# RWKV-7 chunk stage of a one-core decoder step: setup of the next two chunks moved into the levels of the triangular inverse, and the chunk recurrence regrouped

## The diff under test

The stage is written as a pipeline over the super-steps, with two buffers for `AL`, `DD`, `EE`, `AM`, `BK` and `PV` (the second ones in dead parts of `A`).

- Only super-step 0 has a setup of its own. In the others it is cut into five pieces, one put on TensorE in the middle of each level of the super-step before: between the level's first products (old L712) and its second ones (old L718, L719). The order is `RKAP`-`RB` products, `AM` products of one chunk, of the other, `BK` transposes, `PV` transposes. The transposes of `DD` are put into the second chunk of the super-step before. All pieces use `ps[3]`.
- The copy into `AL` goes from VectorE to ScalarE; `DD` is made by GpSimd (by VectorE in super-step 0).
- `OO` and its masking are gone: the level's first products take `AL` itself, and VectorE masks the result as it takes it from PSUM into `GG` (`masked_g`), where ScalarE copied it. The masks of levels 1 to 5 are transposed for that.
- VectorE updates `EE` before `DD`, and the second half's `DD` only after the next level's first mask.
- In the chunks the alternating matmuls of `Q` and of `y` (16 each) become groups of eight with like shapes. The part of `Q` that needs no state is issued ahead (`value_part`), all `Q` is copied in one VectorE instruction, the state update takes two, and `PV` two on ScalarE. `EE` times `Q` runs with `hh` as the outer loop.

The lines removed stand in the kernel above; those added, cut to the core:

```diff
+        q_bank, z_bank, y_bank = ps[0][:, 0:256], ps[3][:, 512:768], ps[3][:, 0:256]
...
+        AM_HOME = lambda s, cc: ps[1 + cc] if s == 0 else ps[3]
+        BK_HOME = lambda s: ps[0] if s == 0 else ps[3]
...
+                pool_step.on(pool.memset(u_sb[:, 0:2048], 0.0))
+                for n in range(2):
+                    pool_step.on(pool.memset(PV_AT[n][0:64, :], 0.0))
+                pool.wait_ge(loaded.sem, loaded.count)
+                pool.wait_ge(pool_step.sem, pool_step.count)
+                for s in range(1, 4):
+                    w(pool, "al_read", s + 1)
+                    S(pool.tensor_tensor(DDs[s % 2], ALs[s % 2], spread(level(0), 8, 1), ALU.mult))
+                    g["d_ready"].on(pool.tensor_tensor(DDs[s % 2], spread(ident, 8, 1), DDs[s % 2], ALU.subtract))
...
+                def value_part(c):
+                    s, cc = c // 2, c % 2
+                    for t in range(4):
+                        for hh in range(2):
+                            mm = pe.matmul(of_head(q_bank, hh, t), AMs[s % 2][:, cc, hh, t, 64:P], PVs[s % 2][:, hh, cc, t, :],
+                                           start=t == 0, stop=c == 0, skip_group_check=True)
+                    if c == 0:
+                        g["q_mm"].on(mm)
...
+                            if l:
+                                w(pe, "ee_up", nth(s, l - 1, cc))
+                            else:
+                                w(pe, "e_read", s + 1)
+                                if s == 0:
+                                    w(pe, "bk_read", 1)
+                            for n in range(4 * cc, 4 * cc + 4):
+                                mm = pe.matmul(ps[0][:, n * P:(n + 1) * P], AL[:, n, :], EE[:, n, :], start=True, stop=True)
+                            g["g_mm"].on(mm)
+                        if nxt < 4:
                             if l == 0:
+                                if s:
+                                    w(pe, "y_read", 2 * s)
+                                    w(pe, "z_read", 2 * s)
+                                else:
+                                    w(pe, "v_read", 1)
+                                products_ab(nxt)
+                            elif l == 1:
+                                w(pe, "al_read", nxt + 1)
+                                products_am(nxt, 0)
+                            elif l == 2:
+                                w(pe, "am_read", 2 * nxt + 1)
+                                products_am(nxt, 1)
+                            elif l == 3:
+                                w(pe, "am_read", 2 * nxt + 2)
+                                token_major(nxt, BK_HOME(nxt), RB, "bk_mm")
                             else:
+                                w(pe, "bk_read", nxt + 1)
+                                token_major(nxt, ps[3], RKAP, "v_mm")
...
+                        if l == 4:
+                            if s == 0:
+                                w(pe, "v_read", 1)
+                            value_part(2 * s)
                     for cc in range(2):
                         c = 2 * s + cc
                         z = Zs[(c + 1) % 2]
+                        if c:
+                            w(pe, "z_read", c)
+                            for t in range(4):
                                 for hh in range(2):
+                                    mm = pe.matmul(of_head(q_bank, hh, t), rk(t, c, RKAP, hh), z[64 * hh:64 * hh + 64, t, :],
+                                                   start=False, stop=True, skip_group_check=True)
                             g["q_mm"].on(mm)
+                            w(pe, "y_read", c)
+                            if cc == 0 and nxt < 4:
+                                w(pe, "v_read", nxt + 1)
+                            for t in range(4):
                                 for hh in range(2):
+                                    pe.matmul(of_head(y_bank, hh, t), z[64 * hh:64 * hh + 64, t, :], rk(t, c, RR, hh),
+                                              start=t == 0, stop=False, skip_group_check=True)
+                        w(pe, "q_read", c + 1)
+                        w(pe, "ee_up", 10 * s + 10)
+                        for hh in range(2):
+                            j = 64 * hh
+                            for t in range(4):
+                                mm = pe.matmul(ps[1][0:64, 512 * hh + 64 * t:512 * hh + 64 * t + 64],
+                                               EE[j:j + 64, 4 * cc + t, j:j + 64], Qs[j:j + 64, t, :], start=True, stop=True)
                             g["p_mm"].on(mm)
+                        if cc == 0:
+                            value_part(c + 1)
+                        elif nxt < 4:
+                            transpose_d(nxt)
+                        if c == 0:
+                            w(pe, "v_read", 2)
+                        w(pe, "p_read", 2 * c + 2)
                         for t in range(4):
                             for hh in range(2):
+                                mm = pe.matmul(of_head(z_bank, hh, t), BK[:, hh, cc, t, :], PV[:, hh, cc, t, :],
+                                               start=True, stop=True)
+                        g["z_mm"].on(mm)
+                        for t in range(4):
+                            for hh in range(2):
+                                mm = pe.matmul(of_head(y_bank, hh, t), PV[:, hh, cc, t, :], AM[:, cc, hh, t, 0:64],
+                                               start=c == 0, stop=True, skip_group_check=True)
                         g["y_mm"].on(mm)
...
+                    if s < 3:
+                        keep_al(s + 1)
+                        keep_bk(s + 1)
+                        keep_v(s + 1)
                     for cc in range(2):
                         c = 2 * s + cc
+                        for hh in range(2):
+                            w(act, "p_mm", 2 * c + hh + 1)
+                            g["p_read"].on(act.activation(PVs[s % 2][0:64, hh, cc], four(ps[1][0:64, 512 * hh:512 * hh + 256]), ACT.Copy))
+                        if cc and s < 3:
+                            keep_e(s + 1)
...
+                def masked_g(s, l, cc):
+                    n = slice(4 * cc, 4 * cc + 4)
+                    w(dve, "g_mm", nth(s, l, cc))
+                    S(dve.tensor_tensor(GG[:, n], pairs(ps[0][:, 512 * cc:512 * cc + 512]), spread(level(l + 1), 4, 1),
+                                        ALU.mult), g["g_read"])
+
+                def update_e(s, l, cc):
+                    n = slice(4 * cc, 4 * cc + 4)
+                    w(dve, "eg_mm", nth(s, l, cc))
+                    S(dve.tensor_tensor(EEs[s % 2][:, n], EEs[s % 2][:, n], pairs(ps[2][:, 512 * cc:512 * cc + 512]),
+                                        ALU.subtract), g["ee_up"])
...
+                        masked_g(s, l, 0)
+                        if l:
+                            update_d(s, l - 1, 1)
+                        masked_g(s, l, 1)
+                        if l in (1, 2) and s < 3:
+                            keep_am(s + 1, l - 1)
+                        update_e(s, l, 0)
+                        if l < 4:
+                            update_d(s, l, 0)
+                        update_e(s, l, 1)
...
+        lower = (ti // (2 * m) == si // (2 * m)) & ((ti // m) % 2 == 1) & ((si // m) % 2 == 0)
+        levels.append((lower.T if l else lower).astype(np.float32))
```

More of the change, by code:

```diff
@@ new lines, in _ @@
+                products_ab(0)
+                for cc in range(2):
+                    products_am(0, cc)
+                token_major(0, BK_HOME(0), RB, "bk_mm")
+                w(pe, "al_read", 1)
+                token_major(0, ps[3], RKAP, "v_mm")
+                w(pe, "am_read", 2)
+                transpose_d(0)
+                for s in range(4):
+                    AL, DD, EE = ALs[s % 2], DDs[s % 2], EEs[s % 2]
+                    AM, BK, PV = AMs[s % 2], BKs[s % 2], PVs[s % 2]
+                    nxt = s + 1
@@ new lines, in _ @@
+                dve.wait_ge(loaded.sem, loaded.count)
+                w(dve, "al_read", 1)
+                S(dve.tensor_tensor(DDs[0], ALs[0], spread(level(0), 8, 1), ALU.mult))
+                g["d_ready"].on(dve.tensor_tensor(DDs[0], spread(ident, 8, 1), DDs[0], ALU.subtract))
+                for cc in range(2):
+                    keep_am(0, cc)
+                for s in range(4):
+                    for l in range(5):
+                        masked_g(s, l, 0)
[8 more added lines that the diff above has]
+                        update_e(s, l, 1)
@@ L831, in _ @@
                         dc = dec[:, :, c].unsqueeze(2).broadcast_to([P, 4, 64])
-                        for half in range(2):
-                            tt = slice(2 * half, 2 * half + 2)
-                            w(dve, "q_mm", 2 * c + half + 1)
-                            S(dve.tensor_copy(Qs[:, tt], qz(half)), g["q_read"])
-                        for half in range(2):
```

(17 more changed lines are left out.)

201 lines of the change are left out of this document (62 added, 139 removed).

## The computation

```
S_t = S_(t-1) diag(w_t) - (S_(t-1) kap_t) b_t^T + v_t k_t^T
y_t = S_t r_t
```

## The kernel as it stood

| | us |
|---|---|
| median of 3 runs (lowest, highest) | 2452.95 (2451.09, 2455.77) |
| profiled execution, its own time | 2449.99 |
| span of its trace | 2448.2 |
| mean granted TensorE clock | 0.908 of full |
| the chunk stage, in the span | 219.5 to 506.5 |

### One profiled run, no edit

One profiled execution on the slowest core, in us unless ns is written; L12 is line 12 of the kernel. 1 busy time (PEld: TensorE's weight loads), 2 busy tenths in 40 slices (PEclk: granted clock), 3 DMA queues, 4 the chain that ended last, 5 costly groups with the idle time before them and its releaser, 6 DMA issues. The chain is left out here.

```text
span 2448.2 us, 32373 instructions
## 1 busy us (share of the span) xinstructions
PE 2186.0 (89%) x13264; PEld 1915.7 (78%) x13264; DVE 655.8 (27%) x1044; ACT 364.5 (15%) x678; POOL 161.0 (7%) x178
## 2 busy tenths in 40 slices
PE   6997889877899999999899877868999999999667
PEld 5876777746788888887688655758999999999656
DVE  4286332353200000003531376240000000000053
ACT  1552111110000000001122111011111111111011
POOL 0011101141300000000000200020000000000010
PEclk9998877778999999999999866968999999999878
DMA  4211000011742222222222210016777788877520
GB/s 149 69 52 43 1 1 1 1 36 47 289 177 72 73 80 84 82 65 67 82 78 69 84 52 20 18 70 227 263 255 262 262 275 277 270 252 261 196 96 35
DMA packets 74179, 293.39 MB, mean 120 GB/s; under 512 B 8577, under 2 KB 9729, under 8 KB 72817
## 3 DMA queue, kind: packets, MB, share of 16 engines
q1 hardware_dynamic: 63504, 254.95, 31.1%
q0 software_dynamic: 8256, 29.64, 3.2%
q10 hardware_dynamic: 2336, 7.62, 0.9%
HBM read 254.87 MB, written 37.31 MB: 119 GB/s over the span
## 5 line engine op out<-in xcount | busy, mean ns | idle before, releaser
L193 PE MATMUL ps<-normed,ring 128*128 128x260 f32 (+1 forms) x3424 | 765.0, 386 | 16.7 <-DVE normed L236 16.7
L193 PEld LDWEIGHTS ps<-normed,ring 128*128 128x128 f32 (+1 forms) x3424 | 653.9, 191 | 124.3 <-issue 22.7
L2170 PE MATMUL ps<-proj,ring 128*128 128x144 f32 x3168 | 392.6, 287 | 6.3 <-DMA ring<-in_w_moe_gu 6.3
L2170 PEld LDWEIGHTS ps<-proj,ring 128*128 128x128 f32 x3168 | 390.7, 191 | 6.8 <-issue 6.7
L2186 PE MATMUL ps<-wide,ring 128*128 128x144 f32 x1584 | 202.8, 288 | 0.0
L2186 PEld LDWEIGHTS ps<-wide,ring 128*128 128x128 f32 x1584 | 196.0, 190 | 0.9
L193 PE MATMUL ps<-proj,ring 128*128 128x260 f32 x640 | 151.5, 398 | 18.2 <-PEq L873 8.4
L193 PEld LDWEIGHTS ps<-proj,ring 128*128 128x128 f32 x640 | 127.1, 199 | 40.7 <-issue 14.0
L193 PE MATMUL ps<-wide,ring 128*128 128x260 f32 x704 | 154.6, 383 | 0.9 <-DVE wide L1182 0.9
L193 PEld LDWEIGHTS ps<-wide,ring 128*128 128x128 f32 x704 | 133.9, 190 | 21.5 <-DVE wide L1182 1.3
L2234 DVE TENSOR_TENSOR wide<-temps,ps 128x144 f32<-128x144 f32 x99 | 30.2, 305 | 397.9 <-PE ps L2170 397.9
(11 more groups left out here) (449 smaller groups left out, 1881.0 us busy)
## 6 DMA issues: line engine op xcount, KB each, us to landing
ring<-in_w_moe_gu SPq DMA_DIRECT2D x198, 512.0 KB, 4.4
ring<-in_w_moe_dn SPq DMA_DIRECT2D x72, 704.0 KB, 5.7
ring<-in_w_gu SPq DMA_DIRECT2D x44, 512.0 KB, 3.5
ring<-in_w_in_cd SPq DMA_DIRECT2D x25, 512.0 KB, 3.5
ring<-in_w_in_ab SPq DMA_DIRECT2D x22, 512.0 KB, 3.5
ring<-in_w_dn SPq DMA_DIRECT2D x16, 704.0 KB, 4.0
ring<-in_w_ple SPq DMA_DIRECT2D x16, 640.0 KB, 3.9
x_slots<-zeros POOLq DMA_DIRECT2D x19, 512.0 KB, 21.1
```

The source lines that it names most:

```text
L193: mm = pe.matmul(dst[0:width, a:a + HALF], slab[:, k * width:(k + 1) * width], x[:, a:a + HALF], start=first and k == 0, stop=last and k = ...
L2170: mm = pe.matmul(hid_psum(m, s), slot(Q_MOE + 2 * m + s)[:, f * P:(f + 1) * P], XG[:, f * W:(f + 1) * W], start=f == 0, stop=f == KD - 1)
```

## Timing with the edit

Faster: a run takes 4.6% less time than it did.

The changed kernel takes 2342.23 us (median of 4 runs, 2338.61 to 2343.12) against 2453.73 (2451.09 to 2455.77) of the kernel before on the same chip: ratio 0.9543 [0.9527, 0.956], 111.5 us less. The forecast was 2349, in a range of 2337 to 2383. The stage, from the issue of its first DMA to the issue of the next block's first, went from 287.0 us to 173.6.

The account below looks back on a forecast made before the run. Three limits were seen: a cross-engine chain in setup, TensorE's records plus a VectorE wait in the inverse, shape changes and low clock in chunks. Super-steps summed to 183.4 against 287.0 us; 2452.95 - 103.6 = 2349, range 2337 to 2383.

Parts of the forecast that it names:

- The clock in the chunks: Chunks: the sum assumed 2.4 GHz everywhere but at the start; this case had chance 0.62.
- Rival 1: Chunks still fall to 1.2 GHz: 28 us more, 2377 us; chance 0.26.
- The chunks: Pair of chunks: 11.15 us against 29; 10.5 in super-step 3, 9.9 in super-step 0.
- `value_part` 0.64 and the state's part of `Q` 0.64, each after a change of shape (0.18): Chunks, after the inverse: these two groups of matmuls take 1.64 us together.
- `EE` times `Q`: Chunks: eight matmuls, four in turn per tile, 0.89 us; by the skill's rule 1.28, twice the alternating 0.64.
- A level without a piece: Inverse: updating `EE` before `DD` saves 0.72 us, so a level goes from 6.37 to 5.65 us.
- With pieces: Inverse levels 0 to 4 carrying the next setup's TensorE work: sum 32.3 us; `RKAP`-`RB` 1.28, `AM` 0.9, changes 0.35.
- The rest of the setup hides: Levels: ScalarE's copies, VectorE's masks and GpSimd's `DD` finish in time; every wait has over 3 us to spare.
- Rival 2: Levels: pieces wait for setup copies, setups cost 13.3 us again; 24 us more, 2373 us; chance 0.05.
- Rival 3: Inverse: pieces keep the clock down there too; stage 21 us longer, 2474 us; chance 0.03.
- The start: Super-step 0's own setup, reordered: 13.45 us, then 2.6 us more for 5.2 us at 1.2 GHz.
- the signs that were listed: Profile after: stage 183 us, one idle over 1 us, levels 6.6 to 7.1 or 5.65, chunk pair 11, clock above 0.9.

Follow-up runs that it names:

- experiment 1: Kernel before, with only the chunks' `Q` and `y` matmuls issued in groups of like shape: 2384.76 us, ratio 0.9718.
- experiment 2: Changed kernel with alternating `Q` and `y` matmuls put back, and no `value_part` issued ahead: 2414.39 us, ratio 0.9844.
- Experiment 7: Changed kernel with the `EE` times `Q` matmuls alternating between the two 64-row tiles: 2336.46 us, ratio 0.9523.
- experiment 5: Changed kernel with VectorE updating `DD` before `EE`, the second half's `DD` no longer waiting into the next level: 2349.05 us, ratio 0.9576.
- experiment 4: Changed kernel with each of the five setup pieces in the levels issued three times: 2363.28 us, ratio 0.9627.
- experiment 3: Changed kernel with the setup of super-steps 1 to 3 back in series after the last `y`: 2360.5 us, ratio 0.9618.
- the second one: Changed kernel, unaltered, run and profiled again beside two kernels with start edits: 2339.29 us, ratio 0.9536.
- experiment 8: Changed kernel with alternating tiles for `EE` times `Q` and three edits removing two waits in super-step 0's start: 2335.13 us, ratio 0.9517.
- experiment 10: Changed kernel with only the three edits to super-step 0's start, tiles left in series: 2333.59 us, ratio 0.9517.
- experiment 11: Changed kernel with alternating tiles and the three start edits, run once more: 2336.36 us, ratio 0.9523.

## Afterwards

### Why the prediction was right, and where its sum was off

The forecast for the stage was 183.4 us, and it took 173.6. Term by term, from the starts of L733 and L707 in the timeline after:

| term of the sum | forecast, us | measured |
|---|---|---|
| start of super-step 0 | 13.45 | 12.95 |
| its inverse (2.6 of it for the clock) | 34.9 | 33.20 |
| inverses of super-steps 1 and 2 | 64.6 | 63.2 |
| super-step 3's inverse | 27.05 | 26.9 |
| chunks of super-step 0 | 9.9 | 8.55 |
| chunks of 1 and 2 | 22.3 | 18.9 |
| chunks of 3, and the end | 11.2 | 9.9 |

- **The clock in the chunks**, the step on which all else hung, was right: 1.00 in super-steps 1 to 3. Rival 1 falls, and experiments 1 and 2 show from both sides that the shapes' order decides it. How much of the gain is the clock's can be estimated from a chunk with a state, from its first `Q` to the end of its last `y`: alternating at 0.50 it takes some 15.3 us (kernel before, from 490.52), alternating at 1.00 some 10.3 (super-step 0 before, from 269.43, where the clock falls only at its end), in groups at 1.00 some 4.6 (experiment 1, from 434.35). So a little under half is the clock, the rest the changes of shape themselves.
- **The chunks** were over-sized by 6 of the 9.8 us. The step that failed is "`value_part` 0.64 and the state's part of `Q` 0.64, each after a change of shape (0.18)". The 0.64 is the stretch of L742's weight loads in the earlier trace rows (its matmuls show 0.78; the 1.02 at 1.2 GHz is of the same kind, with 1.21), a group that VectorE's copies release in two halves, and a stretch holds a last record's tail, within which the next group starts. From start to start the groups above take 0.61 us with a change of shape (348.98 to 349.59, 128-row to 64-row) and 0.52 without one (349.59 to 350.11, both 64-row), against 0.82. The path from the end of `Q` to the next `Q` was forecast at 4.45 us and is 3.93 (350.11 to 354.04); more than half of that difference is `value_part` behind `EE` times `Q`, 0.54 us (351.76 to 352.30) in place of 0.82.
- **`EE` times `Q`** was taken at 0.89 us, "half a 128-column record" each, and is 0.89 (350.87 to 351.76), change included. The prediction also had an estimate of twice the alternating order, from the rule of the Trainium skill (TensorE: Matmul & The Clock Gate, Part 3: Packing small matmuls) that small matmuls run side by side on different tiles of the array. Experiment 7 has 0.62 for that order, so the trace bears out the rule's direction and not the estimated factor: it is 1.4.
- **A level without a piece** was forecast at 5.65 us and takes 5.59; `EE` before `DD` at 0.72, and experiment 5 shows 0.72. **With pieces** 7.1, 6.9, 6.9, 6.6, 4.8 were forecast, and 6.73, 6.87, 6.87, 6.42, 4.72 came. The `RKAP`-`RB` piece was over-sized (1.28, "2 x 0.64", against 0.94 in experiment 4), as it was put together from two such stretches; `AM` at 0.9 was right, and so were the two changes of 0.35 with it (6.87 less 5.59 less 0.90 is 0.38).
- **The rest of the setup hides**, as argued: no piece waits for a copy. GpSimd's two instructions take 2.36 us each (2.5 forecast) and are through long before the transposes. Rival 2's price for setups in series was 24 us; experiment 3 measures 22.7 in the stage. Rival 3, half clock in the levels, is refuted by 1.00 there.
- **The start** is half a microsecond shorter than forecast, and its cost to the clock was named: 2.6 us; it is 1.6 in the first profile (the first level 8.32 us against 6.73) and 2.55 in the second one. What the prediction did not ask is whether that gap had to be there.

Of the signs that were listed, the clock and the levels without a piece came out. Off in size were the stage (173.6 us, not 183), the pairs of chunks (9.4, not 11) and the level with the `BK` piece (6.42, under 6.6), and in the start TensorE idles twice for over a microsecond, not once. All terms of the table erred to the same side, so the forecast time owes nothing to errors that cancel. Two slips of the working change nothing: the inverse of the earlier trace rows ends at 476.30 and not at 476.1, and rival 1's parts add up to 27 and not 28.

Shares of the stage's 113.4 us, each by taking one part out or doing it alone: groups 68 to 72 (1 and 2), setup out of series 23 (3), order of the updates 11 (5). They leave 8 to 11 us (experiment 2 took out `value_part` too). The traces place most of it: the setup itself became shorter in its new order and on its new engines. In series it takes 12.44 us from its first matmul to the inverse in experiment 1 (385.20 to 397.64) and 10.56 in experiment 3 (270.43 to 280.99), and super-step 0's start went from 14.84 to 12.95, four times 1.9 us together. The state-free part of `Q` and the wider copies in the chunks were not taken apart; with the old ones a pair in groups takes 9.92 us up to the next super-step's first matmul (experiment 1, 321.01 to 330.93), and 9.44 in the changed kernel.

### What to carry to other kernels

Read a block of small matmuls by the distance from start to start, not by busy time: TensorE "busy 89%" hid a factor of nearly five in the busy time of `Q` and `y`, which grouping by shape gave back together with the clock. When filling a bound engine with another stage's work, count that work at its full price and look for the gain in the chain of the other engines that it takes away. Here a gap of 3 us on TensorE cost twice, once itself and once in the slow level behind it, so such a wait in a start is worth an edit (6.0 us of stage) even where the stage has gained 113.

### What the runs showed of the hardware

- The price of a change of shape at full clock, from start to start: two records and a change are 0.257 us apart (experiment 2, the mean of fifteen steps from 315.38 to 319.23), eight and a change 0.38 (experiment 1, spacing of its groups of `Q`), sixteen and a change 0.61 (the changed kernel, 348.98 to 349.59), sixteen without a change 0.52 (349.59 to 350.11). Taken against the records of that last group, 0.0325 each, a change costs 0.19 us at pairs, 0.12 at eights and 0.09 at sixteens: alternating, three quarters of the distance is the change.
- A TensorE that is shown busy without a pause can lose its clock and go on without it: in the kernel before it falls between 480.5 and 480.8 with no pause since 477.14, and is 0.50 with 13.00 of 13.00 us shown busy, with alternating shapes. With groups it kept 1.00 for 157 us on end, through pauses of up to 0.69 us (the changed kernel from 238), and through one of 0.85 (experiment 1).
- The gaps of 2.95, 3.38 and 3.73 us (changed kernel, experiment 3) were all followed by 0.50; with gaps of 0.79 and 1.11 us, in the same start with its edits (experiments 8, 10 and 11), the clock stayed at 1.00. In experiment 2 it fell within a gap of 0.79 us, behind alternating shapes, so the length of the gap alone does not decide it.
- Four matmuls in turn on one 64-row tile cost 0.27 us more for a group of eight than alternating ones (0.89 against 0.62), a change of shape included in both.
